# Reordering GpSimd's weight transfers in a diffusion trunk layer: w2's halves and the gate blocks are issued ahead of modulation blocks that wait, and the second FFN's w2 is split around gate blocks

## The chip, the cores and the metric

One Trainium2 chip, all 8 NeuronCores, one launch. Every core works on its own tokens with its own copy of the weights streaming from HBM; the cores don't exchange anything. The metric is the device time in microseconds of the slowest core, as the median of several executions.

## The reference, cut to what matters

One layer of a trunk that takes 16 context requests of 256 tokens and 2 latent requests of 1024 tokens, width 1024, hidden width 2816:

```python
def adaln(cvec, w, b):                      # modulation: nine vectors of 1024 for each request
    m = jax.nn.silu(cvec) @ w + b
    return m.reshape(cvec.shape[0], N_MOD, D_MODEL)

def swiglu(h, w1, w3, w2):
    return (jax.nn.silu(h @ w1) * (h @ w3)) @ w2

def layer(x, mods, l, p, ctx):
    m = [mods[:, j][:, None, :] for j in range(N_MOD)]
    hh = rmsnorm(x, g[0]) * (1 + m[1]) + m[0]
    x = x + 0.5 * m[2] * swiglu(hh, p['ffn1_w1'][l], p['ffn1_w3'][l], p['ffn1_w2'][l])
    hh = rmsnorm(x, g[1]) * (1 + m[4]) + m[3]
    y, ctx_out = token_mixer(hh, p, l, ctx)  # differential attention beside a chunked mLSTM
    x = x + m[5] * y
    hh = rmsnorm(x, g[2]) * (1 + m[7]) + m[6]
    x = x + 0.5 * m[8] * swiglu(hh, p['ffn2_w1'][l], p['ffn2_w3'][l], p['ffn2_w2'][l])
    return x, ctx_out
```

All weights lie in HBM as float32 and are cast to bf16 on their way into SBUF.

## The kernel before, in words

A core holds 1536 tokens in the first FFN (three groups of 512) and 768 of its own afterwards (groups of 512 and 256). Activations lie transposed, channels over partitions, so that TensorE takes a 128x128 block of weights and runs 512 tokens past it.

*First FFN* (`pe_ffn1`, L905). The 22 blocks of 128 hidden channels (called fc 0 to 21) come in two halves of 11. For each fc and each token group `pe_gate_products` (L847) makes eight matmuls with w1 and eight with w3, ScalarE takes silu of the one, VectorE multiplies the two into `gT`. After fc 10, and again after fc 21, the half's products go through the matching half of w2 (L944). The weights w1 and w3 come in six gate blocks, g0 to g5, of 4, 4, 3, 4, 4 and 3 fc: each is two transfers (w1's columns, w3's columns) into a ring of four slots, so a gate block finds room once the block two before it has been read. w2's halves, w0 and w1 here, are four transfers of 704 KB each into one buffer: the first finds it free from the start, a quarter of the second once the first half's product has read that quarter (`S.o`).

*Modulation* is woven in. The matrix `w_ada` comes in 18 blocks of 1 MB. Blocks 0 to 3 are used before the first FFN. Blocks 4 to 17 (a4 to a17) share two buffers, and TensorE multiplies block b with the conditioning (`pe_ada_rows`, L876, the matmuls of L889) at the end of a fixed fc, `ADA_AT[b]`: 3, 4, 5, 7, 8, 9, 11, 12, 14, 15, 16, 18, 19, 21 for a4 to a17. Block b of these can only be loaded once block b - 2 was used: `pool_ada_load` (L662) waits for that on `S.ad_mm`. TensorE's instructions run in program order, so a modulation block that is late holds up the gate products behind it.

*Second FFN* (`pe_ffn2`, L962): the same with 768 tokens, gate blocks g0 to g5 through the same ring, all 22 fc first (L983) and then w2 (L1003), which lies whole in SBUF as four transfers of 1408 KB, quarters q0 to q3.

*Who issues.* All weights are issued by GpSimd (POOL) on one queue, in the order of its program; the tokens x and all small tables go over SyncE's (SP's) queue. A wait in GpSimd's program holds up everything behind it. The order before, with "w:" for what a transfer waits for:

- `pool_ffn1_loads` (L669): g0, a4, g1, a5, a6 (w: a4 used), a7 (w: a5 used), w0, g2 (w: fc 3 done), a8 (w: a6 used), a9 (w: a7 used), g3 (w: fc 7 done), a10, a11, a12 (each w: the block two before), g4 (w: fc 10 done), a13, a14, a15, w1 (w: quarter by quarter, the first half's product), g5 (w: fc 14 done), a16, a17.
- `pool_ffn2_loads` (L692): g0, g1 (w: the merge's products done), q0 to q3 (w: room, `S.x2`), g2 (w: fc 3 done), g3 (w: fc 7 done), g4 (w: fc 10 done), g5 (w: fc 14 done).

The numbering of waits: `S.h3` counts the finished w3 products, three for an fc in the first FFN, two in the second.

Of the kernel before, what the change touches and what calls it, by code (L numbers as in the profile page):

```python
# [33 lines left out]
CGS = (4, 4, 3, 4, 4, 3)  # L34
CG0 = (0, 4, 8, 11, 15, 19)
# [523 lines left out]
ADA_AT = {k: 3 + (k - 4) * 18 // 13 for k in range(4, 18)}  # L559
# [92 lines left out]
def pool_ffn_gate_load(k, run, w1, w3, cg):  # L652

    G, T, S = k.nc.gpsimd, k.T, k.S
    nc = 128 * CGS[cg]
    for w, src in enumerate((w1, w3)):
        slot, _ = RING[(run, cg, w)]
        c0 = KC * 128 * CG0[cg]
        G.dma_start(out=T.ring[slot][:, 0:KC * nc], in_=src[:, c0:c0 + KC * nc]).then_inc(S.wr[slot], 16)


def pool_ada_load(k, b):  # L662
    G, T, S = k.nc.gpsimd, k.T, k.S
    if b >= 6:
        G.wait_ge(S.ad_mm, b - 5)
    G.dma_start(out=T.aw[b % 2][:].rearrange("p k n -> p (k n)"), in_=k.I["w_ada"][b]).then_inc(S.aw[b % 2], 16)


def pool_ffn1_loads(k):  # L669
    G, T, S, I = k.nc.gpsimd, k.T, k.S, k.I  # L670
    ada = 4
    for cg in range(6):

        if cg >= 2:
            G.wait_ge(S.h3, 3 * (CG0[cg - 2] + CGS[cg - 2]))
        pool_ffn_gate_load(k, "ffn1", I["f1w1"], I["f1w3"], cg)

        while ada < 18 and ADA_AT[ada] < CG0[cg] + CGS[cg]:
            pool_ada_load(k, ada)
            ada += 1  # L680
        if cg == 1 or cg == 4:
            for q in range(4):
                if cg == 4:

                    G.wait_ge(S.o, 6 * (q + 1))
                G.dma_start(out=T.w2[:, q * 2816:(q + 1) * 2816], in_=I["f1w2"][cg // 4, q]).then_inc(S.w2[q], 16)
    while ada < 18:
        pool_ada_load(k, ada)
        ada += 1


def pool_ffn2_loads(k):  # L692
    G, T, S, I = k.nc.gpsimd, k.T, k.S, k.I
    for cg in range(6):
        if cg >= 2:
            G.wait_ge(S.h3, 66 + 2 * (CG0[cg - 2] + CGS[cg - 2]))
        else:

            G.wait_ge(S.g4, 48)
        pool_ffn_gate_load(k, "ffn2", I["f2w1"], I["f2w3"], cg)  # L700
        if cg == 1:

            G.wait_ge(S.x2, 16)
            for q in range(4):
                G.dma_start(out=T.w2f[:, q * 5632:(q + 1) * 5632], in_=I["f2w2"][q]).then_inc(S.w2[q], 16)


def pool_ml_load(k, b):
# [68 lines left out]
def pool_program(k):  # L777
# [7 lines left out]
    for b in range(4):  # L785
        G.dma_start(out=T.gT[:, b * 4096:(b + 1) * 4096], in_=I["w_ada"][b]).then_inc(S.aw0[b], 16)
    pool_ffn1_loads(k)

    for b in range(4):
# [32 lines left out]
    for og in range(2):  # L822
        G.dma_start(out=T.wow[og], in_=I["w_mg"][8 + og]).then_inc(S.wow[og], 16)
    pool_ffn2_loads(k)


# [1566 lines left out]
```

## Time and profile before

| what | us |
|---|---|
| median of 3 executions (1202.42 to 1206.55) | 1206.03 |
| the profiled execution | 1203.45 |
| its span, slowest core (6) | 1202.4 |
| spans of cores 0 to 7 | 1190.3, 1201.4, 1199.9, 1187.7, 1198.8, 1185.6, 1202.4, 1188.4 |
| TensorE busy | 1062.3 (88%) |
| VectorE, ScalarE, GpSimd busy | 458.5, 382.8, 85.9 |
| first FFN's gate products begin (core 6) | 68.2 |
| mixer begins | 455.0 |
| merge begins | 909.3 |
| second FFN begins, its w2 begins | 1017.3, 1141.5 |

Rows of the profile are read so. A timeline row has the start, the duration, the engine, the line, the operation with its tiles, and how many instructions are merged in it; in brackets, how long the engine stood idle before and what released it. A row of waits has who waited for whom: the sum in us, how often, the longest. "DMA to landing" is the time from the issue of a transfer to its last byte, as smallest, median and largest of the transfers in the window.

### The profile page before, as it was taken

How to read it: one execution, taken by the hardware profiler on the slowest of the kernel's cores; microseconds unless marked ns; L12 is line 12 of the kernel's file. 1: busy time of each engine (PE TensorE's matmuls, PEld its weight loads, DVE VectorE, ACT ScalarE, POOL GpSimd, SP SyncE). 2: the span in 40 equal slices, each digit the busy share in tenths (PEclk: the TensorE clock that was granted, in tenths of full speed). 3: DMA queues.
4: the chain of work that ended last, by engine and by line, in shares of the span. 5: the costliest groups of instructions: out<-in, count | busy, mean ns of one | idle time of the engine just before them, and what ended most of it. 6: DMA issues, size and time to landing. Idle time of an engine off the chain costs nothing.

```text
span 1202.4 us, 19637 instructions; the slowest of 8 cores (1185.6 to 1202.4 us)
## 1 busy us (share of the span) xinstructions
PE 1062.3 (88%) x6830; PEld 588.4 (49%) x6830; DVE 458.5 (38%) x988; ACT 382.8 (32%) x830; POOL 85.9 (7%) x161
## 2 busy tenths in 40 slices
PE   1379989999989998999999678888869999989998
PEld 0134534444434444555666445555534468546655
DVE  0252112322112356824555456666553336312211
ACT  2311111001211125435344466666663132311100
POOL 2000100000100001000001111111001001000000
PEclk9889999999989999989999999999978999989999
DMA  9991895008694502233153280200076507985011
GB/s 191 220 155 26 133 170 100 1 5 136 114 170 79 109 2 52 40 75 89 37 106 80 76 136 15 59 10 28 10 146 111 104 1 134 173 151 104 20 47 59
DMA packets 30449, 104.43 MB, mean 87 GB/s; under 512 B 7892, under 2 KB 17236, under 8 KB 21780
## 3 DMA queue, kind: packets, MB, share of 16 engines
q0 software_dynamic: 15920, 81.60, 40.0%
q1 hardware_dynamic: 14436, 21.59, 5.4%
q8 instruction: 59, 0.97, 0.3%
q14 instruction: 34, 0.28, 0.1%
HBM read 173.22 MB, written 11.55 MB: 154 GB/s over the span
## 4 chain that ended last, share of the span: by engine, by line
PE 71%; DMA 12%; ACT 6%; issue 5%; DVE 4%; POOL 1%; SPq 0%; ACTq 0%; DVEq 0%; POOLq 0%
PE ps L862 14%; PE ps L944 9%; PE ps L1062 7%; PE ps L983 7%; PE ps L1364 7%; DMA wring<-f1w 6%; PE ps L1051 5%; PE ps L1003 5%; DMA arena<-xT 4%; PE ps L1046 4%; PE ps L1300 3%; ACT arena L1653 2%; DMA wring<-f2w 2%; PE ps L1274 2%; PE ps L1378 2%
## 5 line engine op out<-in xcount | busy, mean ns | idle before, releaser
L862 PE MATMUL ps<-hh,wring 128*128 128x512 bf16 x1056 | 237.8, 386 | 19.0 <-DVE hh L1730 10.2
L1763 DVE TENSOR_TENSOR arena<-arena,ps 128x512 bf16<-128x512 f32 (+1 forms) x110 | 69.7, 635 | 296.5 <-PE ps L862 206.6
L862 PEld LDWEIGHTS ps<-hh,wring 128*128 128x128 bf16 x1056 | 103.7, 100 | 151.2 <-issue 35.1
L1451 ACT ACTIVATE arena<-ps 128x512 f32<-128x512 f32 (+1 forms) x110 | 60.9, 554 | 332.9 <-PE ps L862 238.5
L1062 PE MATMUL ps<-hh,wring 128*128 128x512 bf16 (+1 forms) x704 | 136.7, 342 | 7.0 <-DVE arena L1927 2.2
L983 PE MATMUL ps<-hh,wring 128*128 128x512 bf16 (+1 forms) x704 | 117.6, 330 | 6.0 <-DMA wring<-f2w 5.2
L944 PE MATMUL ps<-arena 128*128 128x512 bf16 x528 | 114.8, 379 | 0.0
L1062 PEld LDWEIGHTS ps<-hh,wring 128*128 128x128 bf16 x704 | 65.3, 98 | 64.2 <-issue 16.7
L983 PEld LDWEIGHTS ps<-hh,wring 128*128 128x128 bf16 x704 | 69.2, 99 | 54.0 <-issue 10.3
L944 PEld LDWEIGHTS ps<-arena 128*128 128x128 bf16 x528 | 51.6, 98 | 62.0 <-issue 0.4
L1051 PE MATMUL ps<-wring,hh 128*128 128x256 bf16 x576 | 71.3, 280 | 0.2 <-issue 0.2
L1771 DVE SCALAR_TENSOR_TENSOR x<-ps,modG,x 128x512 f32<-128x512 f32 (+1 forms) x48 | 29.6, 617 | 98.1 <-PE ps L944 50.7
L1051 PEld LDWEIGHTS ps<-wring,hh 128*128 128x128 bf16 x576 | 55.9, 100 | 11.0 <-issue 3.0
L1274 PE MATMUL ps<-arena 64*128 64x256 bf16 x256 | 37.1, 285 | 26.1 <-ACT arena L1653 19.2
L1003 PE MATMUL ps<-arena 128*128 128x256 bf16 (+1 forms) x352 | 57.4, 326 | 0.0
L843 PE MATMUL pst<-nm_sqb,onesb 128*128 128x512 bf16 (+1 forms) x32 | 13.8, 438 | 44.4 <-ACT nm_sqb L1421 44.3
L1653 ACT ACTIVATE arena<-ps,arena 128x256 bf16<-128x256 f32 x128 | 49.9, 475 | 10.0 <-PE ps L1274 9.9
L1046 PE MATMUL ps<-wring,hh 128*128 128x512 bf16 x192 | 47.5, 394 | 0.0
L1003 PEld LDWEIGHTS ps<-arena 128*128 128x128 bf16 x352 | 34.4, 98 | 22.8
L1421 ACT ACTIVATE nm_sqb<-x 128x1024 bf16<-128x1024 f32 (+1 forms) x24 | 19.5, 835 | 68.2 <-DVE x L1771 20.2
L1300 PE MATMUL ps<-arena 128*128 128x129 bf16 x512 | 37.3, 235 | 1.4 <-DVE arena L2125 0.7
L1300 PEld LDWEIGHTS ps<-arena 128*128 128x128 bf16 x512 | 34.6, 106 | 6.4 <-issue 4.5
(239 smaller groups left out, 1227.6 us busy)
## 6 DMA issues: line engine op xcount, KB each, us to landing
arena<-w_ada POOLq DMA_DIRECT2D x18, 1024.0 KB, 17.4
wring<-w_ml POOLq DMA_DIRECT2D x14, 1024.0 KB, 8.9
wring<-f1w POOLq DMA_DIRECT2D x8, 1024.0 KB, 41.1
wring<-f2w POOLq DMA_DIRECT2D x8, 1024.0 KB, 14.1
arena<-w_mg POOLq DMA_DIRECT2D x6, 1024.0 KB, 25.1
arena<-f1w POOLq DMA_DIRECT2D x8, 704.0 KB, 20.7
arena<-f2w POOLq DMA_DIRECT2D x4, 1408.0 KB, 26.5
nC<-stage SPq DMA_DIRECT2D x16, 256.0 KB, 2.2
```

The lines of the kernel that those rows point to most:

```text
L862: inst = E.matmul(ps[:, 0:n], wv[:, kc, j * 128:(j + 1) * 128], T.hh[:, g, kc, 0:n], start=(kc == 0), stop=(kc == KC - 1))
L944: inst = E.matmul(T.ps[out % 6][:, 0:512], wv[:, fc, (oc % 2) * 128:(oc % 2 + 1) * 128], g3[:, fc, g * 512:(g + 1) * 512], start=(fc == 0) ...
L983: inst = E.matmul(T.ps[2 * (idx % 3) + w][:, 0:n], wv[:, kc, j * 128:(j + 1) * 128], T.hh[:, g, kc, 0:n], start=(kc == 0), stop=(kc == KC ...
L1003: inst = E.matmul(T.ps[n % 6][:, 0:w], wv[:, fc, (oc % 2) * 128:(oc % 2 + 1) * 128], g3[:, fc, g * 512:g * 512 + w], start=(fc == 0), stop ...
L1046: inst = E.matmul(ps[:], hv(T, kc, 768 + u[2] * 128, 128), wv[:, kc, :], start=(kc == 0), stop=(kc == KC - 1))
L1051: inst = E.matmul(ps[:, i * 256:(i + 1) * 256], hv(T, kc, (2 * u[2] + i) * 128, 128), wv[:, kc, c0:c0 + 256], start=(kc == 0), stop=(kc == ...
L1062: inst = E.matmul(ps[:, 0:w], wv[:, kc, c0:c0 + 128], hv(T, kc, t0, w), start=(kc == 0), stop=(kc == KC - 1))
L1274: inst = E.matmul((T.ps[2], T.ps[5])[c][:, j * 256:(j + 1) * 256], ks[64 * c:64 * c + 64, :], T.qT[h % 2][64 * c:64 * c + 64, u * 256:(u + ...
L1300: inst = E.matmul(T.ps[3 + c][:, qt * 256:qt * 256 + 129], ex[:, c, kt, qt * 128:(qt + 1) * 128], v, start=(kt == 0), stop=(kt == nkt - 1))
L1364: inst = E.matmul(ps[:, 0:n], wv[:, kc, c0:c0 + 128], hv(T, kc, t0, n) if act is None else act[:, kc, t0:t0 + n], start=(kc == 0), stop=(k ...
L1653: inst = A.activation(out=T.Es[:, c, kt], in_=ps[:, j * 256:(j + 1) * 256], func=AF.Exp, scale=T.kcol[h % 2][:, 2 * kt + c:2 * kt + c + 1])
L1763: V.tensor_tensor(dst, T.sil[idx % 2][:, 0:n], T.ps[2 * (idx % 3) + 1][:, 0:n], ALU.mult).then_inc(S.mul, 1)
```

## The change

GpSimd's program for the first FFN becomes a list. w0 comes behind a5, ahead of a6; g2 stands ahead of a6 and a7, g3 ahead of a9, g4 and w1 ahead of a12, g5 ahead of a14. Every transfer keeps the wait that it had (w0 none). In the second FFN only q0 and q1 stand ahead of g2; q2 comes behind g2 and q3 behind g3. Nothing is added or removed: the same 83 transfers with the same bytes, and TensorE, VectorE and ScalarE are as they were.

```diff
+def pool_w2_load(k, hf):
+    G, T, S, I = k.nc.gpsimd, k.T, k.S, k.I
+    for q in range(4):
+        if hf:
+            G.wait_ge(S.o, 6 * (q + 1))
+        G.dma_start(out=T.w2[:, q * 2816:(q + 1) * 2816], in_=I["f1w2"][hf, q]).then_inc(S.w2[q], 16)
+
+F1LOADS = ("g0", "a4", "g1", "a5", "w0", "g2", "a6", "a7", "a8", "g3", "a9", "a10", "a11", "g4", "w1", "a12", "a13",
+           "g5", "a14", "a15", "a16", "a17")
+
 def pool_ffn1_loads(k):
+    G, S, I = k.nc.gpsimd, k.S, k.I
+    for what in F1LOADS:
+        n = int(what[1:])
+        if what[0] == "g":
+            if n >= 2:
+                G.wait_ge(S.h3, 3 * (CG0[n - 2] + CGS[n - 2]))
+            pool_ffn_gate_load(k, "ffn1", I["f1w1"], I["f1w3"], n)
+        elif what[0] == "a":
+            pool_ada_load(k, n)
+        else:
+            pool_w2_load(k, n)
+
+def pool_w2f_load(k, q):
     G, T, S, I = k.nc.gpsimd, k.T, k.S, k.I
-    ada = 4
-    for cg in range(6):
-        if cg >= 2:
-            G.wait_ge(S.h3, 3 * (CG0[cg - 2] + CGS[cg - 2]))
-        pool_ffn_gate_load(k, "ffn1", I["f1w1"], I["f1w3"], cg)
-        while ada < 18 and ADA_AT[ada] < CG0[cg] + CGS[cg]:
-            pool_ada_load(k, ada)
-            ada += 1
-        if cg == 1 or cg == 4:
-            for q in range(4):
-                if cg == 4:
-                    G.wait_ge(S.o, 6 * (q + 1))
-                G.dma_start(out=T.w2[:, q * 2816:(q + 1) * 2816], in_=I["f1w2"][cg // 4, q]).then_inc(S.w2[q], 16)
-    while ada < 18:
-        pool_ada_load(k, ada)
-        ada += 1
+    G.dma_start(out=T.w2f[:, q * 5632:(q + 1) * 5632], in_=I["f2w2"][q]).then_inc(S.w2[q], 16)
...
         if cg == 1:
             G.wait_ge(S.x2, 16)
-            for q in range(4):
-                G.dma_start(out=T.w2f[:, q * 5632:(q + 1) * 5632], in_=I["f2w2"][q]).then_inc(S.w2[q], 16)
+            pool_w2f_load(k, 0)
+            pool_w2f_load(k, 1)
+        if cg == 2 or cg == 3:
+            pool_w2f_load(k, cg)
```

## Rows read from the trace of the kernel before

**Rows 1.** Spans and mean granted clock, the two cores the sum is made on.
```profile
core 4: 1198.8 us, clock 0.966
core 6: 1202.4 us, clock 0.967
```

**Rows 2.** Waits of TensorE (PE) on core 6, the two for gate blocks.
```profile
PE ps L862 <- DMA wring<-f1w: 8.8, 4, 3.9
...
PE ps L983 <- DMA wring<-f2w: 5.2, 2, 3.4
```

**Rows 3.** Timeline of PE on core 6, first FFN; L889 ends an fc.
```profile
111.66 0.60 PE L889 MATMUL pst<-arena,silu_c 128*2 128x512 bf16 x8
...
157.40 0.60 PE L889 MATMUL pst<-arena,silu_c 128*2 128x512 bf16 x8
...
164.26 10.46 PE L862 MATMUL ps<-hh,wring 128*128 128x512 bf16 x40 [3.40 <-DMA wring<-f1w]
...
175.44 0.60 PE L889 MATMUL pst<-arena,silu_c 128*2 128x512 bf16 x8
175.98 10.53 PE L862 MATMUL ps<-hh,wring 128*128 128x512 bf16 x48
...
187.23 0.60 PE L889 MATMUL pst<-arena,silu_c 128*2 128x512 bf16 x8
...
346.09 0.60 PE L889 MATMUL pst<-arena,silu_c 128*2 128x512 bf16 x8
...
365.37 0.60 PE L889 MATMUL pst<-arena,silu_c 128*2 128x512 bf16 x8
```

**Rows 4.** Stretch around g5's wait, core 6: engines' busy time, then PEclk, DMA share, GB/s.
```profile
347.00:366.00 19.00, 14.89 (x65) 6.45 (x66) 2.41 (x5) 2.23 (x4) 1.59 (x3) 0.82 1.02 174
```

**Rows 5.** Timeline of PE on core 4, the same two places.
```profile
158.23 0.60 PE L889 MATMUL pst<-arena,silu_c 128*2 128x512 bf16 x8
...
173.29 0.60 PE L889 MATMUL pst<-arena,silu_c 128*2 128x512 bf16 x8
...
343.93 0.60 PE L889 MATMUL pst<-arena,silu_c 128*2 128x512 bf16 x8
...
360.94 0.60 PE L889 MATMUL pst<-arena,silu_c 128*2 128x512 bf16 x8
```

**Rows 6.** Timeline of POOL on core 6: issues of w0 and g2, then second FFN's g2, g3, g4.
```profile
125.12 2.12 POOL L686 DMA_DIRECT2D arena<-f1w  x4
127.20 1.10 POOL L659 DMA_DIRECT2D wring<-f1w  x2
...
1040.69 1.06 POOL L659 DMA_DIRECT2D wring<-f2w  x2 [20.03 <-PE ps L983]
1061.49 1.05 POOL L659 DMA_DIRECT2D wring<-f2w  x2 [19.74 <-PE ps L983]
1084.99 1.05 POOL L659 DMA_DIRECT2D wring<-f2w  x2 [22.45 <-PE ps L983]
```

**Rows 7.** Timeline of POOL on core 4, second FFN's g3 and g4.
```profile
1059.73 1.05 POOL L659 DMA_DIRECT2D wring<-f2w  x2 [19.73 <-PE ps L983]
1081.40 1.05 POOL L659 DMA_DIRECT2D wring<-f2w  x2 [20.62 <-PE ps L983]
```

**Rows 8.** Landings at the start, core 6: a5 alone (issued 6.8), then x's four (2.4-3.9).
```profile
DMA to landing us min/median/max: 82.8/82.8/82.8
...
DMA to landing us min/median/max: 19.1/32.2/49.0
```

**Rows 9.** Landings, four each: w0 (125.1-126.7), w_mg (877.5-879.1), w_mg (910.1-911.7), q0-q3 (1018.6-1020.1).
```profile
DMA to landing us min/median/max: 14.9/21.1/26.8
...
DMA to landing us min/median/max: 10.2/19.0/25.5
...
DMA to landing us min/median/max: 10.2/18.9/28.3
...
DMA to landing us min/median/max: 14.7/26.5/38.6
```

## The prediction

> **What bounds the kernel now.** I read the share of busy time first: TensorE at 88%, so time can only be won where TensorE stands still or runs at a lower clock. The waits of TensorE name who makes it stand still. Ahead of 68 us it is the tokens' path (x, norm), which the change does not shorten. Behind that, the only waits for a transfer on core 6 are four for the first FFN's gate blocks and two for the second's, 8.8 and 5.2 us in sum [rows 2]. The timeline shows where: at the first matmuls of fc 8 (g2), of fc 19 (g5), and in the second FFN of fc 8 (g2 again).
>
> A wait costs more than its idle time. An undisturbed fc that ends in a modulation block takes 187.23 - 175.44 = 11.79 us; the fc that waits for g2 takes 175.44 - 157.40 = 18.04, the one that waits for g5 365.37 - 346.09 = 19.28 [rows 3]. The loss is 6.25 and 7.49 us, of which some 4.4 each is idle. The rest is clock: after g2's wait 40 matmuls took 10.46 us, 262 ns apart, where 48 undisturbed ones take 10.53, 219 ns apart [rows 3]; around g5's wait the granted clock was 0.82 of 2.4 GHz in the mean, so a part of that stretch ran at the lower level of 1.2 [rows 4]. In the second FFN GpSimd's issues are the clock face, since g2, g3 and g4 are released by the ends of fc 3, 7 and 10: four fc take 1061.49 - 1040.69 = 20.80 us, 5.20 each, so three should take 15.6, and from g3 to g4 it was 23.50 [rows 6]. Loss 7.9.
>
> Core 6 loses 6.25 + 7.49 + 7.90 = 21.6 us. Core 4 is not the slowest but loses less: 173.29 - 158.23 - 11.79 = 3.27, 360.94 - 343.93 - 11.79 = 5.22 [rows 5], and 1081.40 - 1059.73 - 15.6 = 6.07 [rows 7], 14.6 in all. So core 4 decides after the change.
>
> Why were the blocks late? Not for want of bandwidth but by place in the queue. g2's room is free when fc 3 ends (111.7 [rows 3]), and it was issued at 127.2, behind two modulation blocks that wait for fc 3 and fc 4, with w0's four transfers just ahead of it at 125.1 [rows 6]. w0 needed no room at all. The second FFN's g2 stood behind 5.6 MB of w2 that is not read before 1141.
>
> **The change part by part.** The transfers stay the same, so each part is a question of when one lands and when TensorE asks. Rates, from runs of four transfers issued together [rows 9]: 704 KB every 4.5 us ((126.7 + 26.8 - 125.1 - 14.9) / 3); 1 MB every 5.6 to 6.6 us, the first of a run 10.2 after its issue; 1408 KB every 8.5 us. Scaled from the 1 MB runs, 768 KB takes 4.2 to 5.0.
>
> *w0 to the start.* It is now issued at 7 to 9 us, behind a5, which lands at 6.8 + 82.8 = 89.6 [rows 8]; w0 lands by 89.6 + 4 x 4.5 = 107.6. It is read from fc 10 on, so its own date does not matter; what matters is that the queue is empty when g2 comes. The danger is that w0 takes bandwidth from x, the last piece of which lands at 52.9 [rows 8]. From both sides: 0 if the queue is served in order, 18 us (all four transfers) if w0 gets ahead of what TensorE's start needs. I take 0. The ten weight transfers before it are all issued by 7.3 and were served until 89.6, so w0's turn comes when x is long there.
>
> The Trainium skill speaks against this at first sight: "DMA: Bandwidth & Descriptors", section "Issuing engines are not separate DMA queues", says that transfers issued by different engines run on the same DMA engines and interleave. By that sentence alone w0 would be on the engines beside x. Its section "Queues, rings and completion order" has the engines go round between queues rather than between transfers, which leaves x's share as it is now. The first reading would give the 18 us, the second 0; the long 49 us for x against the busy queue shows the sharing [rows 8], but not which.
>
> *g2 ahead of a6 and a7.* Issued when fc 3 ends, at about 112.2 (0.5 for the issue itself, since w0's four took 2.12 [rows 6]). It lands by 112.2 + 10.2 + 5.0 = 127.4, and TensorE asks at 158. The wait is gone: 6.25 us on core 6. What is late next is a6, now behind g2: 112.2 + 10.2 + (4.2 to 5.0) + (5.6 to 6.6) = 132.2 to 134.0, asked for two fc later at 111.7 + 2 x 11.79 = 135.2. Margin 1.2 to 3.0 us, cost 0. a7 and a8 land 5.6 to 6.6 after, and are asked for at 157 and 169.
>
> *g3 ahead of a9.* g3 has no hurry (asked for behind the first half's product). Its 2 MB now stand ahead of a9, issued at 157.9, asked for at 157.4 + 2 x 11.79 = 181.0. The third of a run of 1 MB transfers lands 10.2 + 2 x 5.6 = 21.4 to 10.2 + 2 x 6.6 = 23.4 after issue: 179.3 to 181.3. Margin -0.3 to 1.7; this is the tightest place. I take 0.3 us lost.
>
> *g4 and w1 ahead of a12.* w1 adds a wait for the first half's product, with a12 queued behind it; a12 itself waits for fc 11, after that product. Cost 0. w1 lands during half two, 60 us ahead of its use.
>
> *g5 ahead of a14.* The same two sizes as g2 and a6, again two fc between the issue and the request: margin 1.2 to 3.0 us. g5 lands within some 15 us of fc 14's end and is asked for four fc later. 7.49 us won on core 6.
>
> *The second FFN.* q1 lands at 1018.6 + 14.7 + 8.5 = 1041.8 [rows 9]. g2, issued at 1040.7, follows and lands by 1041.8 + 10.2 + 5.0 = 1057 at the worst; TensorE asks at 1061.0. Won: 7.9. Then q2, 8.5 more, up to 1065.5. g3, issued at 1061.5, lands by 1065.5 + 2 x 6.6 = 1078.7 at the worst; asked for at 1061.0 + 15.6 = 1076.6 (w1's part) and 1.7 us later (w3's), so between 0 and 0.4 us late at the worst, early by 2 or more at the faster rate. q3 lands by 1087.2, g4 by 1100.4 at the worst, its w3 part asked for at 1097.4 + 1.7 = 1099.1: late by 1.3 only with the 10.2 us of a queue that stood empty, which it does not. I take 0.
>
> Nothing after the first FFN is tied to a clock: transfers of the mixer are released by TensorE's own progress, so what is won shifts everything.
>
> **Sum.** Core 6: 1202.4 - 21.6 = 1180.8. Core 4: 1198.8 - 14.6 = 1184.2 [rows 1]; the other six, worked out alike from their own timelines, stay at or below that. The slowest span is 1184.2 + 0.3 = 1184.5; the profiled execution's time stood 1.05 above its span: 1185.6. That execution was 2.6 below the median of the runs shown, so against the median I say **1188**.
>
> **The rivals.**
> *A: the modulation blocks take the wait over.* a6, a9 and a14 each some 3 us late, with 1.7 us of lower clock (40 x 43 ns, as behind g2) after two of them: 12 us back, 1200. For it: margins of 1 to 3 us on a queue whose rate moved by a sixth between two runs [rows 9]. Against it: all three dates hold at the slower of the two rates, but for 0.3 us. A milder form (one block late by 3) stays within my range.
> *B: the second FFN's wait moves to g3 or g4.* q2 and q3 stand in front of them. If the queue does 1408 KB in 11 us and 1 MB in 7.5, g4 comes 5 us late, with the 1.7 of clock: 1195. Against it: 8.5 us was measured in this very stage.
> *C: w0 competes with x at the start,* 18 us: 1188 + 18 = 1206, no change.
> *D: slower.* Same place as A, but at a9: if 3 MB take more than 23.1 us, TensorE waits; with 2.5 MB at the same rate in front of a6 and a14, the three waits grow together. To lose the whole gain they must reach some 8 us each, the third transfer landing 31 us after issue. Then 1188 + 3 x 9 = 1215. For it: at the start, beside x, ten blocks took until 89.6, 8.8 us each from 1.9 on, so three would take 26 [rows 8]. Against it: x is gone by then, and even 26 is short of 31.
> *E: it does not do what it says,* because another wait ends last at fc 8 (VectorE or ScalarE): 1206 as before. Against it: neighbouring fc have the same consumers and run at 11.79 with no wait.
>
> **How the numbers follow.** Forecast 0.74, A 0.07, B 0.08, C 0.05, D 0.03, E 0.03. What half a per cent (6 us) cannot tell from no change lies between 1200 and 1212: A half, C and E are there, so same 0.11; D and a little of C are slower, 0.04; faster 0.85. The range: executions before spread by 4 us, clock stretches fall differently on each core (2 to 3 us), A's mild form and B reach 1195 to 1198; below, a median equal to the profiled time, or less than the full 2.6 above it, and core 4 without its later waits: 1181. So 1181 to 1198.
>
> **What would show it.** Right: no wait of TensorE for a gate block in the waits; fc 8 and fc 19 of 11.8 us; g3 to g4 in the second FFN 15.6 us apart; the merge beginning some 8 to 14 us earlier on each slow core. Wrong: TensorE at L889 waiting for w_ada (A, D), at L983 for a gate block at fc 11 or 15 (B), a first gate product later than 68 (C), or spans of the eight cores that stay as far apart as they are.

## The result and the profile after

| | median us | lowest to highest | ratio to before, 95% interval |
|---|---|---|---|
| before | 1204.63 | 1202.42 to 1206.55 | |
| the change | 1188.74 | 1187.35 to 1190.11 | 0.9865 [0.9844, 0.9887] |

An execution in which cores of a die show a lower granted clock and the time is over 1% longer for it is left out of every median and ratio of this document. Forecast: 1188. The profiled execution took 1188.6 with a span of 1187.6. The spans of three cores after, which answer [rows 1], with the granted clock's mean over the whole span:

```profile
core 1: 1180.2 us, clock 0.971
...
core 4: 1187.6 us, clock 0.970
...
core 6: 1187.0 us, clock 0.961
```

Core 4 is the slowest, as forecast, but it gained 11.2 us instead of 14.3. In the three other executions of the change the slowest was core 7, core 5 and core 1. TensorE's waits after (core 4; who waited for whom, sum in us, times, longest) no longer hold a line for a gate block, where [rows 2] had two. Behind the start, one new line takes their place:

```profile
PE pst L901 <- DMA arena<-w_ada: 2.7, 1, 2.7
```

L901 is L889 of before: the product with a modulation block. The timeline of TensorE on core 4 shows which (start, duration, engine, line, operation, count, idle time before); L874 was L862. The answer to [rows 3, 5]:

```profile
157.29 0.60 PE L901 MATMUL pst<-arena,silu_c 128*2 128x512 bf16 x8
158.05 10.31 PE L874 MATMUL ps<-hh,wring 128*128 128x512 bf16 x47 [0.16 <-issue]
...
169.08 0.60 PE L901 MATMUL pst<-arena,silu_c 128*2 128x512 bf16 x8
...
183.63 0.60 PE L901 MATMUL pst<-arena,silu_c 128*2 128x512 bf16 x8 [2.69 <-DMA arena<-w_ada]
184.44 11.94 PE L874 MATMUL ps<-hh,wring 128*128 128x512 bf16 x47 [0.21 <-issue]
...
344.18 0.60 PE L901 MATMUL pst<-arena,silu_c 128*2 128x512 bf16 x8
...
355.96 0.60 PE L901 MATMUL pst<-arena,silu_c 128*2 128x512 bf16 x8
```

fc 8 now takes 169.08 - 157.29 = 11.79 us (15.06 before), fc 19 takes 355.96 - 344.18 = 11.78 (17.01 before). But fc 9 takes 183.63 - 169.08 = 14.55: TensorE waits for a9, and behind it 47 matmuls need 11.94 us instead of 10.31. The stretch behind that wait, in the view of busy time (core 4; us, then each engine's busy time, the granted clock, DMA share, GB/s):

```profile
184.00:198.00 14.00, 13.72 (x67) 6.54 (x62) 2.41 (x5) 2.38 (x4) 1.59 (x3) 0.88 0.64 108
```

A granted mean of 0.88 of 2.4 GHz: a part of these 14 us ran at 1.2. On core 6 the same picture, 2.00 us idle and 48 matmuls in 12.22 where 10.53 is undisturbed:

```profile
169.02 0.60 PE L901 MATMUL pst<-arena,silu_c 128*2 128x512 bf16 x8
169.56 10.53 PE L874 MATMUL ps<-hh,wring 128*128 128x512 bf16 x48
182.88 0.60 PE L901 MATMUL pst<-arena,silu_c 128*2 128x512 bf16 x8 [2.00 <-DMA arena<-w_ada]
183.42 12.22 PE L874 MATMUL ps<-hh,wring 128*128 128x512 bf16 x48
```

Cores 0, 3 and 5 wait for a9 too (1.7, 1.3, 1.6 us); cores 1, 2 and 7 don't. On these three the first part of g3 landed 7.5 to 7.7 us after its issue, on the five that wait 9.0 to 10.6. In the second FFN, GpSimd's issues of g2, g3 and g4 on core 6 answer [rows 6] (L995 was L983):

```profile
1033.23 1.05 POOL L659 DMA_DIRECT2D wring<-f2w  x2 [21.08 <-PE ps L995]
...
1054.03 1.07 POOL L659 DMA_DIRECT2D wring<-f2w  x2 [19.21 <-PE ps L995]
...
1069.63 1.07 POOL L659 DMA_DIRECT2D wring<-f2w  x2 [14.00 <-PE ps L995]
```

From g3 to g4 it is 15.60 us, the undisturbed length, where it was 23.50. From the first gate product to the last, the second FFN takes 116.1 to 116.4 us on every core; before, 120.2 to 124.2.

The landings on core 4 (smallest, median, largest us from issue to last byte) answer [rows 8, 9]. In order: w0's four, issued 7.3 to 8.9; a6, issued 113.2; g3's two, issued 157.9 and 158.4; a9, issued 158.9; a14, issued 300.4; the second FFN's g3, issued 1054.3 and 1054.8.

```profile
DMA to landing us min/median/max: 88.5/94.0/99.3
...
DMA to landing us min/median/max: 21.0/21.0/21.0
...
DMA to landing us min/median/max: 10.5/13.8/17.1
...
DMA to landing us min/median/max: 24.4/24.4/24.4
...
DMA to landing us min/median/max: 21.3/21.3/21.3
...
DMA to landing us min/median/max: 9.9/13.1/16.3
```

a9, issued at 158.95, landed 24.4 us later at 183.4; it was asked for at 157.3 + 2 x 11.79 + 0.02 = 180.9. The two parts of g3 landed at 168.4 and 175.5, so the queue needed 7.1 and then 7.9 us for a MB. a6 landed at 134.2 (asked for at 135.1), a14 at 321.7 (asked for at 322.0), the second FFN's g3 at 1071.1 (asked for at 1053.8 + 15.6 + 1.7 = 1071.1).

### The profile page after: what moved, and what is told of

It reads as the page before. It is cut to its first block, busy times and chain, and to the rows that moved or that the text cites. A ratio compares the mean times of both kernels' runs of the same rounds, so it can differ in the third digit from the quotient of the medians.

```text
span 1187.6 us, 19533 instructions; the slowest of 8 cores (1179.1 to 1187.6 us)
## 1 busy us (share of the span) xinstructions
PE 1048.2 (88%) x6726; PEld 588.1 (50%) x6830; DVE 458.5 (39%) x988; ACT 383.3 (32%) x830; POOL 86.2 (7%) x161
## 4 chain that ended last, share of the span: by engine, by line
PE 76%; DMA 8%; ACT 6%; issue 5%; DVE 4%; ACTq 0%; SPq 0%; DVEq 0%; POOL 0%; POOLq 0%
PE ps L874 18%; PE ps L956 9%; PE ps L995 8%; PE ps L1074 8%; PE ps L1376 7%; PE ps L1063 5%; PE ps L1015 5%; DMA arena<-xT 4%; PE ps L1058 4%; PE ps L1312 3%; ACT arena L1665 3%; DMA arena<-w_ada 2%; PE ps L1286 2%; PE ps L1390 2%; DMA wring<-f2w 1%
## 5 line engine op out<-in xcount | busy, mean ns | idle before, releaser
L874 PE MATMUL ps<-hh,wring 128*128 128x512 bf16 x1035 | 231.1, 383 | 12.5 <-DVE hh L1742 10.2
L1775 DVE TENSOR_TENSOR arena<-arena,ps 128x512 bf16<-128x512 f32 (+1 forms) x110 | 69.8, 635 | 279.3 <-PE ps L874 197.1
L874 PEld LDWEIGHTS ps<-hh,wring 128*128 128x128 bf16 x1056 | 103.0, 99 | 139.5 <-issue 21.2
L1074 PE MATMUL ps<-hh,wring 128*128 128x512 bf16 (+1 forms) x678 | 134.6, 345 | 9.6 <-ACT arena L1493 2.7
L995 PE MATMUL ps<-hh,wring 128*128 128x256 bf16 (+1 forms) x692 | 114.3, 325 | 1.7 <-DVE arena L1775 0.9
L995 PEld LDWEIGHTS ps<-hh,wring 128*128 128x128 bf16 x704 | 68.8, 98 | 46.8 <-issue 2.0
L1783 DVE SCALAR_TENSOR_TENSOR x<-ps,modG,x 128x512 f32<-128x512 f32 (+1 forms) x48 | 29.6, 618 | 98.1 <-PE ps L956 49.2
L1058 PE MATMUL ps<-wring,hh 128*128 128x512 bf16 x184 | 45.1, 388 | 0.6
```

Source lines behind the costliest of these rows:

```text
L874: inst = E.matmul(ps[:, 0:n], wv[:, kc, j * 128:(j + 1) * 128], T.hh[:, g, kc, 0:n], start=(kc == 0), stop=(kc == KC - 1))
L995: inst = E.matmul(T.ps[2 * (idx % 3) + w][:, 0:n], wv[:, kc, j * 128:(j + 1) * 128], T.hh[:, g, kc, 0:n], start=(kc == 0), stop=(kc == KC ...
L1058: inst = E.matmul(ps[:], hv(T, kc, 768 + u[2] * 128, 128), wv[:, kc, :], start=(kc == 0), stop=(kc == KC - 1))
L1074: inst = E.matmul(ps[:, 0:w], wv[:, kc, c0:c0 + 128], hv(T, kc, t0, w), start=(kc == 0), stop=(kc == KC - 1))
L1775: V.tensor_tensor(dst, T.sil[idx % 2][:, 0:n], T.ps[2 * (idx % 3) + 1][:, 0:n], ALU.mult).then_inc(S.mul, 1)
```

## The experiments

Each kernel is the change with the edit shown; the lines named above have slightly lower numbers in them (L898 or L900 for L901, L871 or L873 for L874, L992 to L994 for L995). Ratios are to the kernel before, in the same rounds. The first median rests on two executions, that of the change again on three, the others on four to seven.

| kernel | median us | ratio, 95% interval |
|---|---|---|
| first FFN alone | 1195.81 | 0.9926 [0.9902, 0.9950] |
| second FFN alone | 1196.75 | 0.9924 [0.9897, 0.9950] |
| a9 first | 1184.54 | 0.9836 [0.9815, 0.9857] |
| a6, a9, a14 first | 1186.68 | 0.9846 [0.9829, 0.9863] |
| the change again | 1188.38 | 0.9873 [0.9856, 0.9890] |
| a9 first, again | 1187.91 | 0.9864 [0.9843, 0.9884] |
| a6, a9, a14 first, again | 1184.47 | 0.9844 [0.9825, 0.9862] |
| the same, second FFN's quarters later | 1188.41 | 0.9876 [0.9859, 0.9892] |
| w0's move alone | 1198.67 | 0.9953 [0.9938, 0.9968] |
| w0 ahead of g0, a9 and a14 first | 1199.43 | 0.9957 [0.9940, 0.9974] |
| a8 behind g3 too | 1200.16 | 0.9968 [0.9956, 0.9980] |

### Do the two halves add up?

First FFN's order alone:

```diff
-            pool_w2f_load(k, 0)
-            pool_w2f_load(k, 1)
-        if cg == 2 or cg == 3:
-            pool_w2f_load(k, cg)
+            for q in range(4):
+                pool_w2f_load(k, q)
```

> The first FFN's new order alone, the second FFN's four quarters of w2 ahead of g2 as before. My theory (the two halves of the change add up, each core loses its own waits): the first FFN gives core 6 some 10 us and core 4 some 5, the second FFN's wait at fc 8 stays at 4 to 8 us, so the slowest core ends near 1195 and the median near 1196. Rival (the second FFN's wait is what is left of the first's, since cores that come at the same moment slow each other's transfers down): with the cores closer together the second wait grows by 2 to 4 us and the median is 1199 or more. Second rival: the first FFN alone holds the whole gain, 1189.

The median is 1195.81, as expected; the profiled execution took 1194.58. TensorE's waits on core 5, where the first FFN's a9 and the second FFN's g2 both show:

```profile
PE ps L992 <- DMA wring<-f2w: 5.9, 2, 4.3
...
PE pst L898 <- DMA arena<-w_ada: 2.0, 1, 2.0
```

The second FFN's wait is 4.3 to 6.0 us over the eight cores, against 3.6 to 5.4 before: on core 5, 3.6 before and 5.9 now. So there is a little of the first rival in the waits, but the time is not the 1199 that it gave.

Second FFN's split alone:

```diff
-F1LOADS = ("g0", "a4", "g1", "a5", "w0", "g2", "a6", "a7", ...
+F1LOADS = ("g0", "a4", "g1", "a5", "a6", "a7", "w0", "g2", "a8", "a9", "g3", "a10", "a11", "a12", "g4", "a13", "a14", "a15", "w1", "g5", "a16", "a17")
```

> The second FFN's split of w2 alone, the first FFN in the order of before. My theory: only the loss at fc 8 of the second FFN goes, 7.9 us on core 6, 7.1 on core 1, 3.9 on cores 3 and 5, so the slowest core ends near 1194 to 1195, median near 1196; waits for w1 and w3 blocks in the first FFN stay at 7 to 9 us on the slow cores. Rival (q2 and q3 behind g2 and g3 only move the wait to fc 11 or fc 15): a wait of 2 to 6 us at a later gate block and a median of 1200 or more.

Median 1196.75. The waits for the first FFN's gate blocks are there (core 1), and for the second's only 0.2 and 0.3 us on two cores:

```profile
PE ps L873 <- DMA wring<-f1w: 8.2, 4, 4.1
```

0.9926 x 0.9924 = 0.985, the whole change 0.9865 and 0.9873: the halves add up, within their intervals.

### What does a9 behind g3 cost?

```diff
-... "a8", "g3", "a9", "a10", ...
+... "a8", "a9", "g3", "a10", ...
```

> The whole change, but a9 goes ahead of g3 again. My theory (the forecast's step that missed is a9 behind g3's 2 MB: it landed at 183.4 where 181.0 was asked, a wait of 1.3 to 2.7 us on five cores and some 1.7 us of lower clock behind it): no wait of TensorE for a modulation block from a4 on, fc 9 of 11.8 us on every core, slowest core near 1183 to 1184, median 1184 to 1186. Rival (the spread of the cores, 1179 to 1188, comes from where the stretches of lower clock fall in the mixer, 454.5 against 456.5 us): the wait goes but the slowest core stays at 1187 to 1188 and the median at 1188.

Behind the start no core waits for a modulation block. Core 4's timeline, three ends of fc 11.79 us apart, fc 9 among them:

```profile
157.87 0.60 PE L900 MATMUL pst<-arena,silu_c 128*2 128x512 bf16 x8
...
169.66 0.60 PE L900 MATMUL pst<-arena,silu_c 128*2 128x512 bf16 x8
...
181.45 0.60 PE L900 MATMUL pst<-arena,silu_c 128*2 128x512 bf16 x8
```

The median is 1184.54. The change had not run in those rounds; so both ran once more, side by side:

> The change itself once more, on the chip and in the rounds of the next three, so that they can be set against it directly: 1187 to 1190, a wait for a9 of 1 to 3 us on three to six cores, none for a gate block of either FFN above 0.5 us.

> a9 ahead of g3, beside the change itself. My theory (a9 behind g3 costs the wait of 1.3 to 2.7 us and some 1.7 us of clock on the cores that end last): 3 to 4 us below the change, 1184 to 1186. Rival (the slowest core is set by the clock's stretches in the mixer, and the first difference, 1184.5 against 1188.7 on another chip's runs, was chance): within 1 us of the change.

1188.38 and 1187.91: this time 0.5 us, or 1.1 by the ratios. The change's own profile has the wait for a9 on five cores again (1.3 to 2.4 us on cores 0, 2, 4, 6 and 7). With a9 first it is gone again on every core, and yet core 6 ends at 1186.5 while core 4 ends at 1179.2. Their mixers (core 6, then core 4, from about the first matmul to the merge's):

```profile
442.00:901.00 459.00, 390.96 (x3078) 245.61 (x3120) 250.93 (x629) 245.21 (x606) 49.41 (x87) 0.94 0.30 62
...
440.00:894.00 454.00, 392.00 (x3130) 243.28 (x3129) 252.43 (x633) 246.09 (x607) 49.41 (x87) 0.95 0.30 63
```

Core 6's mixer took 460.6 us with 60.1 us of it at the lower clock, core 4's 453.9 with 44.4. So both theories hold a part: the wait costs up to 2.7 us and on some cores 1.6 of clock, but the slowest of eight can be one whose mixer had more of the lower clock. In both sets of rounds the kernel with a9 first stands at 0.9836 and 0.9864, the change at 0.9865 and 0.9873: 1 to 3.5 us of gain, with intervals that overlap. All executions together speak for a gain: of the twenty with a9 ahead of g3 (these and those of the next section) eleven lie below 1187.04, the lowest of the change's seven; the means are 1186.1 and 1188.6.

Why did a MB take 7.1 and 7.9 us here, and not the 5.6 to 6.6 of the sum? Those two rates are means of unlike pieces. In the kernel before, core 6 issued four transfers of 1 MB at 877.5, 878.1, 878.6 and 879.1. Taken one by one:

```profile
DMA to landing us min/median/max: 10.2/10.2/10.2
...
DMA to landing us min/median/max: 16.8/16.8/16.8
...
DMA to landing us min/median/max: 21.1/21.1/21.1
...
DMA to landing us min/median/max: 25.5/25.5/25.5
```

They landed at 887.7, 894.9, 899.7 and 904.6: 7.2 us for the second, 4.9 for each of the last two. Core 7 issued the same four at 867.1, 867.7, 868.2 and 868.7:

```profile
DMA to landing us min/median/max: 7.7/7.7/7.7
...
DMA to landing us min/median/max: 12.0/12.0/12.0
...
DMA to landing us min/median/max: 17.4/17.4/17.4
...
DMA to landing us min/median/max: 23.3/23.3/23.3
```

They landed at 874.8, 879.6, 885.6 and 892.0: 4.8, then 6.0 and 6.4 us. So a MB took 4.8 or 4.9 us while one of the two was loading and 6.0 to 7.2 while both were. Cores 0 and 1, 2 and 3, 4 and 5 show the same in this stage: the one ahead begins with 4.8 or 4.9 us, the one behind ends with 4.7 to 4.9, and between them it is 5.6 to 7.8. In the change such neighbours issue g3 within 2.1 us of each other, and the two MB behind its first took 6.6 to 7.9 us each on all eight cores. That neighbours slow each other is what these rows point to. Each core's times are counted from its own start, though, and no run set two neighbours apart on purpose, so it is not shown.

### And all three modulation blocks first?

```diff
-... "w0", "g2", "a6", "a7", "a8", "g3", "a9", ... "g5", "a14", ...
+... "w0", "a6", "g2", "a7", "a8", "a9", "g3", ... "a14", "g5", ...
```

> The whole change, but each of a6, a9 and a14 goes ahead of the gate block that becomes free at the same moment (g2, g3, g5); w0, w1 and the second FFN as in the change. My theory: the same as with a9 ahead alone, 1184 to 1186, since a6 and a14 landed in time, if by 1 us and by 0.3 us on the worst core; g2 lands some 10 us later than in the change, near 138, asked for at 158, g5 near 321, asked for at 346. Rival (the margins of a6 and a14 are used up in other executions, whose slowest cores lie at 1190): another 1 to 2 us, median 1183 to 1184. Second rival (a late gate block comes back): a wait at fc 8 or fc 19 and 1190 or more.

> a6, a9 and a14 each ahead of the gate block that is released at the same moment, beside the change itself. My theory: 3 to 4 us below the change and within 1.5 us of the kernel with a9 alone moved, since a6 and a14 cost nothing in the change. Rival (a14's margin of 0.3 us on the worst core is used up in other executions): 1 to 2 us below the one with a9 alone moved.

0.9846 and 0.9844, twice alike, 2 to 4 us below the change; no wait in the first FFN on any core in either profile. g2 lands at 130.7 (core 4, the second time; asked for at 157) and g5 at 313.3 (asked for at 340), both earlier than expected. From the order with a9 alone moved it can't be told apart.

The same order, and in the second FFN only q0 ahead of g2:

```diff
-            pool_w2f_load(k, 0)
-            pool_w2f_load(k, 1)
-        if cg == 2 or cg == 3:
-            pool_w2f_load(k, cg)
+            pool_w2f_load(k, 0)
+        if 2 <= cg <= 4:
+            pool_w2f_load(k, cg - 1)
```

> As the one before, and in the second FFN only q0 stays ahead of g2; q1, q2 and q3 come behind g2, g3 and g4. My theory (in the second FFN the change left no wait above 0.5 us, so there is nothing more to win): g3 lands some 3 us and g4 some 8 us earlier, waits of 0.2 to 0.5 us at L994 go, the time stays within 1 us of the one before. Rival (those margins run out in some executions and set the upper end): 1 to 2 us lower. Other side: q3, issued at fc 10's end of the second FFN behind g4, lands near 1105, asked for at 1160, so no new wait.

A miss: 1188.41, ratio 0.9876, 4 us above the one before, though the profiled execution took 1183.3. Core 0 waited at g3 and g4, and four others 0.3 to 0.6 us:

```profile
PE ps L993 <- DMA wring<-f2w: 1.4, 2, 1.1
```

g4's second part landed at 1086.1 there, 22.9 us after its issue and no sooner than in the change (21.1 on core 4). The edit could not bring it forward: in both orders one quarter stands between g2 and g3 and one between g3 and g4. From g3 to g4 the queue was busy without a pause, at 5.6 to 7.3 us a MB. Why the median is higher is not settled by waits of this size.

### Which part made g2 late, and is the queue served in order?

w0's move alone:

```diff
+F1LOADS = ("g0", "a4", "g1", "a5", "w0", "a6", "a7", "g2", "a8", "a9", "g3", "a10", "a11", "a12", "g4", "a13", "a14", "a15", "w1", "g5", "a16", "a17")
```

with the second FFN as before.

> Of the change only w0's move to the start: a6 and a7 stay ahead of g2, a12 ahead of g4, a15 and w1 ahead of g5, the second FFN as before. My theory (it is the place in the queue that made g2 late, and w0's four transfers were most of it): g2 issued near 124.5 behind a7, landing by 146, asked for at 158, so the wait at fc 8 goes without g2 moved past a modulation block, and there is no wait for a9; the wait at fc 19 (up to 4 us idle, 7 lost) and the second FFN's stay. Core 6 like 1202 - 6 = 1196, median 1198 to 1200. Rival (g2 must go ahead of a6 and a7 to be in time): a wait of 1 us or more at fc 8 and 1202 to 1205.

Median 1198.67, inside the range. Core 6 has the waits of fc 19; at fc 8 no core has one:

```profile
343.25 1.67 PE L871 MATMUL ps<-hh,wring 128*128 128x512 bf16 x7 [1.20 <-DMA wring<-f1w]
...
347.57 10.46 PE L871 MATMUL ps<-hh,wring 128*128 128x512 bf16 x40 [2.65 <-DMA wring<-f1w]
```

So moving w0 was enough for g2, and g2's place ahead of a6 and a7 took away no further wait. The next kernel puts w0 first of all, and a9 and a14 ahead of g3 and g5:

```diff
-"g0", "a4", "g1", "a5", "w0", "g2", "a6", "a7", "a8", "g3", "a9", ... "g5", "a14", ...
+"w0", "g0", "a4", "g1", "a5", "g2", "a6", "a7", "a8", "a9", "g3", ... "a14", "g5", ...
```

> w0 ahead of g0 instead of behind a5, the modulation blocks first elsewhere. It asks what w0 at the start would cost if it were not last. My theory (the queue is served in order, x has its own share): w0 takes some 18 to 20 us of the queue from 50 on, g0's two parts land near 77 and 85 instead of 58 and 66, x's last piece stays at 52 to 54, TensorE's first gate product moves from 68.4 to 77, its w3 part to 85, so the first FFN starts 14 to 16 us late and the median is 1200 to 1203. Rival (transfers share the engines whatever their place): g0 lands where it did and x later, and the start moves by less than 5 us.

1199.43, just under the range expected. The landings on core 6: the four modulation blocks at the head of GpSimd's queue (issued 1.9 to 3.7), x's four on SP's (2.4 to 3.9), w0's four (4.2 to 5.8):

```profile
DMA to landing us min/median/max: 17.0/31.2/46.9
...
DMA to landing us min/median/max: 18.0/32.2/48.1
...
DMA to landing us min/median/max: 51.3/58.9/64.1
```

x landed no later (its largest is 49.4 in the change), and g0 came late. TensorE's first products on core 6:

```profile
76.46 3.57 PE L873 MATMUL ps<-hh,wring 128*128 128x512 bf16 x8 [19.29 <-DMA wring<-f1w]
...
83.94 16.24 PE L873 MATMUL ps<-hh,wring 128*128 128x512 bf16 x67 [3.92 <-DMA wring<-f1w]
```

So w0, issued at 4.2, did not run beside x: it landed from 55.5 to 69.8, behind the blocks issued ahead of it, while x was complete at 52.0. GpSimd's queue was served in the order of issue; in the change's profile all but one of its 83 transfers land in that order on each core (the exception, a small table, is 0.2 to 0.8 us early). That w0 behind a5 cost nothing was no luck.

### The disputed wait, made larger

```diff
-... "g2", "a6", "a7", "a8", "g3", "a9", ...
+... "g2", "a6", "a7", "g3", "a8", "a9", ...
```

> The change, with g3 ahead of a8 as well as of a9: the disputed wait made larger. My theory (a modulation block lands after what stands before it at 7 to 8 us a MB, and TensorE waits for it in program order): g3 issued at 158, a8 lands near 182, asked for at 169: a wait of some 13 us in place of the 1 to 3 for a9, with clock behind it, so 1188.7 + 12 = 1200 to 1203. Rival (a wait there is covered by slack later, in the half's product or the mixer): less than half of it shows, below 1195.

1200.16. TensorE on core 3:

```profile
183.76 1.02 PE L900 MATMUL pst<-arena,silu_c 128*2 128x512 bf16 x8 [13.68 <-DMA arena<-w_ada]
184.72 12.28 PE L873 MATMUL ps<-hh,wring 128*128 128x512 bf16 x48
```

Waits of 10.0 to 13.7 us over the cores, and a time 11 us above the change's: nothing later covered such a wait.

## Why the prediction was right, and where it was not

- **The three losses at gate blocks, and that they go: right.** fc 8 and fc 19 of the first FFN fell to 11.8 us, the second FFN's three fc to 15.6, on every core. The sign that each slow core's merge begins 8 to 14 us earlier held on cores 1 and 2 (14.1 and 12.9), not on cores 6 and 4 (7.4 and 5.5), the two that waited longest for a9.
- **w0 to the start costs nothing: right,** and shown by its counterpart: the same transfers ahead of g0 cost some 13 us, by the ratios, against the nearest order with w0 behind a5, the one with a6, a9 and a14 first. Rival C is out. In that counterpart the first four large transfers of the two queues landed in turn (core 6: 18.9, 29.6, 38.7 and 50.6 on GpSimd's; 20.5, 30.7, 40.1 and 52.0 for x), and those behind them waited. The trace agrees with the round between queues that the Trainium skill's "DMA: Bandwidth & Descriptors" describes in "Queues, rings and completion order".
- **a9 behind g3: mis-sized.** The sum had 0.3 us. Measured: 1.3 to 2.7 us idle on five cores, with 1.6 to 1.7 of clock on cores 4 and 6. The term that failed is the rate, 5.6 to 6.6 us a MB from transfers of the merge; here it was 7.1 and 7.9. The sum's own row from the first FFN, 704 KB in 4.5 us, comes to 6.5 a MB, and is too fast as well. The same error ate the other margins: a14 had 0.3 us left instead of 1.2 to 3.0, the second FFN's g3 none instead of up to 2. It is not a matter of which block stands first: with a9 first (core 4) g3's parts still took 6.9 and 7.1 us. That the mean of a stage in which neighbours were apart was used for one in which they load together would explain the difference; it was not tried, and stays an argument.
- **g4 in the second FFN: the sum is not as it says.** The 1.3 us late at the worst were put down to 10.2 us of an empty queue; 1087.2 + 2 x 6.6 = 1100.4 has no such term in it. It came to nothing: g4's second part landed at 1091.5 (core 4), some 0.7 us ahead of the request.
- **Core 4 decides: luck.** It was the slowest in one of four executions, and for another reason. Of the 3.1 us it fell short, a9 has all and more: fc 9 took 2.8 us longer and the matmuls behind it 1.6, against 0.3 in the sum; core 4 had come to fc 8 0.9 us earlier than before. Core 6 ended at 1187.0 and not at 1180.8: 3.8 us for a9 and 2.3 in the mixer, 456.6 us where it took 454.3 before. That the six others stay at or below core 4's 1184.2 was wrong for cores 0 and 3 (1185.4, 1185.5).
- **The median's offset: wrong.** I added 2.6 us, since the profiled execution before lay that far below its median. After, the difference is 0.1. Against the span alone the forecast was 3 us too low (1184.5, measured 1187.6), against the offset 2.5 too high. The two misses cancel: that 1188 came so close to 1188.74 is luck, the range was not.
- **Rival A in its mild form is what happened:** one block late, within the range. B, D and E did not show in the change. D's mechanism is real: in the kernel with a8 behind g3, waits of 10.0 to 13.7 us for one block took most of the gain back.

## What to carry to other kernels

A transfer that needs no room, issued behind waits for something else, delays everything after it on its queue: here moving such a transfer alone freed the first late block. When two loads are released by the same event, issue first the one that is asked for first; here the orders that did so, with the second FFN as in the change, had medians 0.5 to 4.2 us below it. Take the rate for such a margin from the stage itself and not from a later one, transfer by transfer and not as a mean, and look at what the neighbouring core loads at that moment. Count a wait of TensorE with the slower matmuls that can follow it.

## What the runs showed of the hardware

A wait of 2.0 us on core 6 and one of 2.7 on core 4 were each followed by a stretch at the lower clock (on core 4, 47 matmuls in 11.94 us and a granted mean of 0.88); waits of 1.3 to 1.7 us on cores 0, 3 and 5 were not. The length alone does not decide it: in the change's second profile core 4 waited 2.0 us for a9 and the granted clock stayed at 1.00, and in the kernel before core 0 waited 2.8 us at fc 8 and its next 40 matmuls took 8.79 us, at a granted 1.00.

The same mixer, with the same instructions, took 453.9 us on one core and 460.6 on another, with 44 and 60 us of the lower clock in it. Which core is the slowest changes from execution to execution (4, 7, 5 and 1 in the four of the change), so a gain of 2 us in one stage is hard to see in four executions.

In the profiled execution of the kernel before, one core of each pair (0 and 1, 2 and 3, 4 and 5, 6 and 7) ended at 1185.6 to 1190.3 us and the other at 1198.8 to 1202.4; by the rows of cores 6 and 7 above, a MB that took 4.8 or 4.9 us while one of the two loaded took 6.0 to 7.2 while both did.
